# Five of twenty output tiles summed by TensorE in PSUM instead of by VectorE, in the last stage of a hybrid encoder layer

### Which function is being tuned?

```python
def rms_norm(x, w):
    xf = x.astype(jnp.float32)
    y = xf * lax.rsqrt(jnp.mean(xf * xf, axis=-1, keepdims=True) + NORM_EPS)
    return (y * w.astype(jnp.float32)).astype(x.dtype)

def encoder_layer(x, c, p, l):
    ...
    x = x + gt1 * rms_norm(token_mixer(h, p, l), p['norm_post_mix'][l])
    h = rms_norm(x, p['norm_pre_ffn'][l]) * (1 + sc2) + sh2
    y = expert_choice_ffn(h, p['w_router'][l], p['w_gate_e'][l], p['w_up_e'][l], p['w_down_e'][l])
    return x + gt2 * rms_norm(y, p['norm_post_ffn'][l])
```

### What was edited?

For the tiles 3, 6, 9, 12 and 15 VectorE only multiplies by gate times norm weight, without 1/rms, and does not add. ScalarE makes a 128 x 128 matrix with 1/rms on its diagonal. TensorE adds (diagonal matrix) x (scaled tile) and (identity) x (residual) in two banks of PSUM, four float32 products of 512 columns for a tile. ScalarE copies the two banks over the output buffer and issues the store. ScalarE does this at fixed places of its loop over tiles: the matrix one step after the tile's batch of 1/rms has been asked for, the copy two steps later.

```diff
+        BY_PE = (3, 6, 9, 12, 15)
+        dg = M.sb("dg", [P, 2, P])
+        s_dg, s_pe, s_oa = M.sem("scale_matrix"), M.sem("summed"), M.sem("made_by_pe")
...
+        def batch_of(n):
+            return [i for i, (a, z) in enumerate(BATCHES) if a <= n < z][0]
+
+        def sum_bank(i, h):
+            return pg[i % 2 * 2 + h]
...
                 def store(n):
...
-                    act.wait_ge(s_o, n + 1)
+                    if n in BY_PE:
+                        act.wait_ge(s_oa, BY_PE.index(n) + 1)
+                    else:
+                        act.wait_ge(s_o, n + 1 - sum(j <= n for j in BY_PE))
                     act.dma_start(dst, o_tile(n)).then_inc(s_st[n % NO], 16)
+
+                def scale_matrix(i):
+                    act.wait_ge(s_r, batch_of(BY_PE[i]) + 1)
+                    wait(act, s_pe, i - 1)
+                    act.activation(dg[:, i % 2], K.ident[:], ACT.Copy, scale=rs_fin[:, BY_PE[i]:BY_PE[i] + 1]).then_inc(s_dg, 1)
+
+                def keep_sum(i):
+                    act.wait_ge(s_pe, i + 1)
+                    for h in range(2):
+                        ins = act.copy(o_tile(BY_PE[i])[:, h * 512:(h + 1) * 512], sum_bank(i, h)[:])
+                    ins.then_inc(s_oa, 1)
 
                 for n in range(NT):
                     act.wait_ge(s_y[n % NY], 16 * (n // NY + 1))
                     wait(act, s_q, n - 3)
                     act.activation(junk_tile(n), y_tile(n), ACT.Square, accum_out=ss[:, n:n + 1]).then_inc(s_q, 1)
-                    if n >= 6:
+                    for i, j in enumerate(BY_PE):
+                        if n == BATCHES[batch_of(j)][1] + 1:
+                            scale_matrix(i)
+                        if n == BATCHES[batch_of(j)][1] + 3:
+                            keep_sum(i)
+                            store(j)
+                    if n >= 6 and n - 6 not in BY_PE:
                         store(n - 6)
                 for n in range(NT - 6, NT):
-                    store(n)
+                    if n not in BY_PE:
+                        store(n)
...
                 for n, t in enumerate(ORDER):
-                    dve.wait_ge(s_r, [i for i, (a, z) in enumerate(BATCHES) if a <= n < z][0] + 1)
                     wait(dve, s_st[n % NO], 16 * (n // NO))
+                    if n in BY_PE:
+                        dve.wait_ge(s_q, n + 1)
+                        dve.tensor_tensor(o_tile(n), y_tile(n), K.gate1[:, 0 if t < NP else 1], ALU.mult).then_inc(s_m, 1)
+                        continue
+                    dve.wait_ge(s_r, batch_of(n) + 1)
...
                 peeled(pe, N_EXP, body)
+                pe.wait_ge(K.s_x1, 16 * NT)
+                for i, n in enumerate(BY_PE):
+                    pe.wait_ge(s_dg, i + 1)
+                    pe.wait_ge(s_m, n + 1)
+                    wait(pe, s_oa, i - 1)
+                    for h in range(2):
+                        cols = slice(h * 512, (h + 1) * 512)
+                        pe.matmul(sum_bank(i, h)[:], dg[:, i % 2], o_tile(n)[:, cols], start=True, stop=False)
+                        ins = pe.matmul(sum_bank(i, h)[:], K.ident[:], kept_x1(K, ORDER[n])[:, cols], start=False, stop=True)
+                    ins.then_inc(s_pe, 1)
```

### What does the profiler show before the change?

How to read it: one execution, slowest core, us unless ns; L and a number is a source line. 1 busy time by engine, 2 the same in 40 slices (tenths; PEclk the granted TensorE clock), 3 DMA queues, 4 the chain that set the end, 5 groups by cost and what they waited for, 6 DMA issues and landing times. The chain is left out here.

```text
span 3520.0 us, 58258 instructions
## 1 busy us (share of the span) xinstructions
PE 3339.6 (95%) x21917; PEld 2831.7 (80%) x21917; DVE 2148.5 (61%) x4025; ACT 1613.0 (46%) x2481; POOL 619.8 (18%) x801
## 2 busy tenths in 40 slices
PE   7999999999999999999999499999999999999992
PEld 5777777677778777787777399999999999999991
DVE  3655555454688888655555766555555655655556
ACT  3656666453444444454454244444444444444443
POOL 1111101341122222042323101001111111111102
PEclk9999999999999999999999599999999999999996
DMA  7544444556555555666665555555555555555577
GB/s 236 170 131 155 150 151 148 171 187 191 175 180 155 160 159 156 188 227 198 210 206 185 206 183 169 166 172 167 166 173 173 173 173 169 166 172 173 167 251 286
DMA packets 540755, 633.07 MB, mean 180 GB/s; under 512 B 82432, under 2 KB 421984, under 8 KB 540576
## 3 DMA queue, kind: packets, MB, share of 16 engines
q1 hardware_dynamic: 492768, 484.99, 42.9%
q0 software_dynamic: 40944, 135.07, 12.1%
q10 hardware_dynamic: 6864, 10.60, 0.8%
HBM read 504.72 MB, written 125.86 MB: 179 GB/s over the span
## 5 line engine op out<-in xcount | busy, mean ns | idle before, releaser
L2989 DVE TENSOR_TENSOR moe_w_lo<-c_w_raw,moe_w_hi 128x2048 fp32r<-128x2048 f32 x192 | 439.7, 2290 | 367.1 <-ACT moe_w_hi L2903 364.6
L111 PE MATMUL moe_pg<-c_parts,moe_w_hi 128*128 128x320 f32 x2048 | 634.4, 310 | 0.7 <-DVE c_parts L3028 0.7
L113 PE MATMUL moe_pg<-c_parts,moe_w_lo 128*128 128x320 f32 x2048 | 632.6, 309 | 0.0
L112 PE MATMUL moe_pg<-c_parts,moe_w_hi 128*128 128x320 f32 x2048 | 632.6, 309 | 0.0
L2903 ACT CAST moe_w_hi<-c_w_raw 128x2048 fp32r<-128x2048 f32 x192 | 364.5, 1898 | 86.9 <-PE moe_pd L3164 73.0
L111 PEld LDWEIGHTS moe_pg<-c_parts,moe_w_hi 128*128 128x128 f32 x2048 | 384.5, 188 | 2.2 <-DVE c_parts L3028 0.9
L112 PEld LDWEIGHTS moe_pg<-c_parts,moe_w_hi 128*128 128x128 f32 x2048 | 384.5, 188 | 0.6
L113 PEld LDWEIGHTS moe_pg<-c_parts,moe_w_lo 128*128 128x128 f32 x2048 | 384.4, 188 | 0.0
L111 PE MATMUL gla_pd<-c_parts,gla_w_hi 128*128 128x512 f32 x640 | 260.1, 406 | 9.7 <-DVE c_parts L1265 5.1
L113 PE MATMUL gla_pd<-c_parts,gla_w_lo 128*128 128x512 f32 x640 | 253.2, 396 | 0.0
L112 PE MATMUL gla_pd<-c_parts,gla_w_hi 128*128 128x512 f32 x640 | 251.6, 393 | 0.0
(11 more groups left out here) (420 smaller groups left out, 7344.0 us busy)
## 6 DMA issues: line engine op xcount, KB each, us to landing
c_w_raw<-in_w_gate_e_dram SPq DMA_DIRECT2D x64, 1024.0 KB, 4.7
c_w_raw<-in_w_up_e_dram SPq DMA_DIRECT2D x64, 1024.0 KB, 4.7
c_w_raw<-in_w_down_e_dram SPq DMA_DIRECT2D x64, 1024.0 KB, 4.9
c_w_raw<-in_w_in_dram SPq DMA_DIRECT2D x80, 512.0 KB, 3.8
c_w_raw<-in_w_in_dram SPq DMA_DIRECT2D x35, 1024.0 KB
mix_sg<-scratch_gate SPq DMA_DIRECT2D x40, 512.0 KB, 5.4
scratch_gate<-gla_sg POOLq DMA_DIRECT2D x79, 256.0 KB, 2.7
c_h_raw<-scratch_hT SPq DMA_DIRECT2D x33, 512.0 KB, 6.9
```

Of the source, the lines that this page charges most:

```text
L111: pe.matmul(out, w_hi, x_hi, start=start, stop=False)
L112: pe.matmul(out, w_hi, x_lo, start=False, stop=False)
L113: return pe.matmul(out, w_lo, x_hi, start=False, stop=stop)
L2989: dve.tensor_tensor(w_lo[:, m % 2], w_raw[:, m % 2], w_hi[:, m % 2].bitcast(F32), ALU.subtract).then_inc(s_wlo, 1)
```

### What were the times without the change?

| what | value |
|---|---|
| median of three runs (lowest to highest) | 3518.16 us (3517.53 to 3520.88) |
| profiled execution: its own time, and its span | 3521.79 us, 3520.0 us |
| PE, DVE, ACT, POOL busy, share of the span | 95%, 61%, 46%, 18% |
| end of the last expert matmul, first load of the last stage issued | about 3453.4 us, 3460.24 us |
| last add of VectorE starts | 3515.72 us, 1.22 us long |

### What did the forecast say?

VectorE was taken to set the pace in the last 40 us, with little slack behind it. Tile 16 some 3.5 us later plus 2 us for late stores gave +5.5 us: 3523.7 us, 8 times in 10 between 3516.5 and 3531.

### Did it help?

Run time stayed within half a per cent, up by 0.26%.

| what | before | after |
|---|---|---|
| median, eight runs each | 3520.26 us | 3529.32 us |
| ratio, 95% interval | | 1.0026, 1.0017 to 1.0034 |
| profiled execution: its own time, and its span | 3521.79 us, 3520.0 us | 3527.34 us, 3525.3 us |
| the stretch: first squares start to last add ends | 3463.32 to 3516.94: 53.62 us | 3460.36 to 3521.20: 60.84 us |

The kernel became 9.1 us slower. The expert stage happened to end 3 us earlier in the profiled execution after, so the two last stages are best laid side by side by the stretch in the last row of the table, which grew by 7.2 us.

The account below looks back on a forecast made before the run.

Parts of the forecast that it names:

- The saved adds: VectorE, last stage: five adds of 1.22 us go, 6.1 us at most; tile 3's is lost waiting for 1/rms.
- The stop of ScalarE: ScalarE's in-order loop: each copy waits for TensorE's sum, about 5.5 us; ScalarE falls some 7 us behind at tile 3.
- The sum of the parts: Last stage: tile 16 some 3.5 us later, another 2 us from stores of tiles 12, 15 and 13; +5.5 us.
- The likeliest case in the forecast: Whole kernel: time within 0.2% of before, chance 0.58; slower had 0.38, faster 0.04.
- little slack: Last 40 us: behind VectorE, busy 38.8 us, transfers take 0.88 of DMA time and 1/rms returns just in time.
- The forecast's 3.7 and 7.5 us: TensorE's sum for one tile: eight instructions of 0.47 us, 3.7 us at full clock, 7.5 us at half.

### Why was the prediction right, and what it mis-sized?

**The main cause.** The forecast was 3523.7 us, 8 times in 10 between 3516.5 and 3531: 5.5 us over 3518.16, the median of three runs of the kernel before. Measured were 3529.32 us against 3520.26, 9.1 us more; of the 5.6 us by which the forecast time was short, 2.1 are the kernel before, whose median over eight runs is higher. The way of the loss came as forecast: ScalarE goes through the last stage in order: squares, the copy of a sum, stores. At each of the five copies it stands until TensorE has the sum, 21.5 us in all, 8.07 us of it at tile 3. The squares and stores behind the copy are what VectorE needs next: the 1/rms of later tiles and free output buffers. VectorE then waits 11.5 us for stores (none before) and 1.7 us more for 1/rms, and the five adds of 1.22 us that it saves give back 6.1: the stage grows by 7.2 us in the profile. With half of TensorE's products left out (the residual of the five tiles is then missing), and all else the same, the kernel takes 1.1 us more than the kernel before, with an interval (-1.1 to 5.3 us) that includes no loss.

**The saved adds (right).** The forecast said that five adds of 1.22 us are at most 6.1 us, and that tile 3's is lost since tile 4 waits for its 1/rms. After, VectorE waits 1.19 us there. Tile 6's is lost too, in the 7.78 us that VectorE then waits before tile 7. From tile 7 to tile 16 three adds are skipped, yet the lag behind the kernel before shrinks only from 5.5 to 4.4 us: waits of 1.15 us (a store) and 1.52 us (1/rms) eat the rest.

**The stop of ScalarE (right in kind, too small).** The forecast took 5.5 us for a sum, and with two copies of 0.58 us ScalarE some 7 us behind. The first sum took 6.7 us, and ScalarE stood 1.4 us before it began, waiting for VectorE to scale tile 3, a wait that the forecast did not count. ScalarE came to the squares of tile 8 9.4 us later than before (20.94 us after the first squares instead of 11.57). The granted clock was 0.50, that is 1.2 GHz, until 3478.6, for 6.0 of the 6.7 us of the sum; the forecast had it rise in the middle. With the clock at 1.00 (2.4 GHz) from the start, by idle products ahead of it, the same sum took 3.7 us, ScalarE's stop 5.05 us instead of 8.07, and the loss was 5.3 us instead of 9.1 (4.1 instead of 7.2 by the stage in the profile; the intervals of the two times overlap).

The Trainium skill, "TensorE: Matmul & The Clock Gate", Part 1, says that an idle TensorE stands at 1.2 GHz and goes to 2.4 GHz only after a while of sustained work; by that a sum that comes after an idle stretch starts at half speed, and the trace agrees (clock 0.50 at the start of the sum, after 22.4 us without work). After a gap of only 4.1 us, ahead of the sum of tile 12, the clock was still at 1.00.

**The sum of the parts (mis-sized).** The forecast had tile 16 3.5 us late and 2 us more at the end, +5.5 us. In the profile tile 16 is 4.4 us late, and the last tile 7.2 us: at the end VectorE waits 0.38 and 2.24 us for the stores of tiles 12 and 13, of which the first stands behind its own sum and the second behind those of tiles 12 and 15. After the last add 4.1 us remain instead of 3.1; why is not shown. That is 8.3 us in the profile and 9.1 in the medians: the order of events held, and the term that was too small is ScalarE's stop, that is TensorE's time for a sum and the wait before it, and what hangs on it. The likeliest case in the forecast was a change within 0.2%; measured was 0.26% slower, with an interval of 0.17 to 0.34%.

**Why there was nothing to win (argued, from rows).** The forecast read the DMA share of 0.88 as little slack. By parts it is none: before, the DMA engines ran at 1.02 to 1.03 of their time, 415 to 420 GB/s, from 3477 to 3503.7 us. By these rows a faster VectorE would have met that at once. With half the sums, and five adds fewer on VectorE, there was no gain either, but VectorE still stood 6.34 us before tile 7 there, and the skipped adds only made up for a part of that. No run had the adds gone with no sum to wait for.

**What else was ruled out.** The copies and matrices as such: given to ScalarE in the kernel before, at the same places, they leave the stretch from first squares to last add at 53.65 us (53.62 before). A loss that is the sum of five equal parts: tile 3 by TensorE alone costs 5.4 us (interval 3.2 to 9.5) where a fifth of 9.1 is 1.8. The other four alone cost 5.2 us by the medians and 2.9 by the stage in the profile, all five 9.1 and 7.2. So the stop at tile 3 weighs most; that a later stop falls partly into a delay that is there already fits these numbers, but is argued. A slowing of VectorE or ScalarE by TensorE's reads of the same buffers: VectorE's multiply and add take 1.28 and 1.22 us and ScalarE's squares about 1.05 us, before and after.

**What stays open.** With the copies moved to the places of the old stores, the stretch in the profile is 3.0 us longer than before, while the medians say 6.1 us (2.8 to 9.2 by the interval). In that profile another 1.5 us lie outside the span: the execution took 3.3 us more than its span, that of the kernel before 1.8. And the first squares of the last stage start anywhere from 3459.25 to 3464.53 us in the eight profiles, though the stages ahead do the same work in all. So losses that differ by 2 or 3 us are told apart by the rows of the stage and not by these medians. How long the kernel would take with the copies and stores of the five tiles in a queue that nothing else waits for, no run shows.

### What carries over to other kernels?

Work that is moved to an idle engine costs what its consumer has to wait, not what it occupies: ask which in-order queue will stand for the result, and what else stands behind it there. Price the first burst on an idle TensorE at half clock, and in plain float32 at its own rate: here sums of 3.4 us at full clock took 6.7 us at first and 3.6 us at the last. Look at the DMA share by parts of a stage before taking microseconds off its busiest engine.

### What did the hardware show that was not expected?

A plain float32 product of 512 columns by 128 x 128 weights was two instructions of 0.43 us each at full clock (the two take 0.87 us in the chain at the end of the stage) and 0.85 us each at half (the products of tile 3's sum start 1.71 us apart): 3.4 and 6.8 us for the four products of a tile. The forecast's 3.7 and 7.5 us, taken from products with 64 columns of weights, came near.

In the change the clock followed the work with a delay, both up and down. It rose only 6.0 us into tile 3's sum, as the first two rows show, and later fell while TensorE worked. From the table of stretches:

```profile
3478.40:3478.60 0.20, 0.20 (x1) 0.00 (x0) 0.20 (x2) 0.00 (x0) 0.00 (x0) 0.50 1.04 307
3478.60:3478.80 0.20, 0.20 (x2) 0.00 (x0) 0.20 (x1) 0.00 (x0) 0.00 (x0) 0.98 0.87 266
...
3500.60:3504.70 4.10, 0.00 (x0) 0.00 (x0) 4.03 (x5) 3.60 (x8) 0.00 (x0) 1.00 1.02 418
3504.70:3505.60 0.90, 0.90 (x2) 0.49 (x3) 0.90 (x1) 0.90 (x2) 0.00 (x0) 1.00 1.03 423
3505.80:3508.80 3.00, 3.00 (x5) 1.06 (x4) 1.48 (x3) 1.22 (x4) 1.20 (x2) 0.52 0.46 188
3509.20:3513.40 4.20, 4.20 (x10) 1.52 (x8) 4.13 (x4) 1.07 (x2) 0.00 (x0) 0.98 0.30 125
```

Ahead of tile 12's sum TensorE idles for 4.1 us and the clock is still at 1.00; it begins tile 12's sum at full speed, falls to half within it, while it works, and is back at full for tile 15's.
